# Transposing normalised row tiles by DMA instead of by TensorE in a hybrid decoder layer

## The edit

The unit `nb` (TensorE), the bank that it took in PSUM and the unit `ea` (ScalarE) are gone. A new unit `tr` has SyncE issue one transposing DMA for each tile, from XN to the tile's place in HT or H2T. The unit `ev` now comes once for four tiles: VectorE waits for their four transfers, then scales and shifts 512 columns at a time in place, in SBUF. H2T becomes one view; XN is free again when its transfer has landed; the norm units (`na`) move to other places in the order.

```diff
         if tc < 3:
-            for k, n in enumerate((3, 7, 10, 14)):
-                t = 4 * (tc + 1) + k
-                extra[n] = [("nb", t)] + ([("na", t + 1)] if t + 1 < NT else [])
+            for k, n in enumerate((1, 4, 7, 10)):
+                extra[n] = [("na", 4 * (tc + 1) + k)]
...
-        put((13.5, 17.5, 25.5, 29.5)[t], ("nb", t))
-        put(40.0 + t // 2, ("ea" if t % 2 else "ev", t))
+        put((9.5, 11.5, 19.5, 23.5)[t], ("tr", t))
+    put(40.0, ("ev", 0))
...
         if u[0] == "na":
             put(now, ("ns", u[1]))
             put(now + 1.8, ("xn", u[1]))
+            put(now + 2.0, ("tr", u[1]))
+            if u[1] % 4 == 3:
+                put(now + 6.5, ("ev", u[1] // 4))
...
-        H2T = [view(O_WIN + c * 4096, [128, 2048], BF16) for c in range(8)]
+        H2T = view(O_WIN, [128, 8, 2048], BF16)
...
-                        pe.wait_ge(s["v_ev"], n_ev(u[1]))
-                        if u[1] in (1, 2, 3):
-                            pe.wait_ge(s["a_ev"], 8 * ((u[1] + 1) // 2))
+                        pe.wait_ge(s["v_ev"], 8 * (tc + 1))
...
-                    pe.wait_ge(s["v_xn"], t + 1)
-                    freed(u)
-                    P = bank(BANK[u]).bitcast(BF16)
-                    for c in range(8):
-                        ins = pe.transpose(P[:, c * 128:(c + 1) * 128], XN[t % 2][:, c * 128:(c + 1) * 128], IDENT)
-                    ins.then_inc(s["pe_tr"], 1)
...
                     if t >= 2:
-                        dve.wait_ge(s["pe_tr"], t - 1)
+                        dve.wait_ge(s["d_t%d" % ((t - 2) % 8)], 16 * ((t - 2) // 8 + 1))
...
                 elif u[0] == "ev":
-                    t = u[1]
-                    tc, t4 = divmod(t, 4)
-                    dve.wait_ge(s["pe_tr"], t + 1)
-                    P = bank(BANK["nb", t]).bitcast(BF16)
...
+                    q = u[1]
+                    for t in range(4 * q, 4 * q + 4):
+                        dve.wait_ge(s["d_t%d" % (t % 8)], 16 * (t // 8 + 1))
...
                     for c in range(8):
-                        if t < 16:
-                            dst, a, b = HT[tc % 2][:, c, t4 * 128:(t4 + 1) * 128], A1, MODFM[:, c:c + 1]
+                        if q < 4:
+                            tile, a, b = HT[q % 2][:, c, :], A1, MODFM[:, c:c + 1]
                         else:
-                            dst, a, b = H2T[c][:, (t - 16) * 128:(t - 15) * 128], A2, MODFM[:, 24 + c:25 + c]
-                        dve.tensor_scalar(out=dst, in0=P[:, c * 128:(c + 1) * 128], scalar1=a[:, c:c + 1], scalar2=b,
+                            tile, a, b = H2T[:, c, (q - 4) * 512:(q - 3) * 512], A2, MODFM[:, 24 + c:25 + c]
+                        dve.tensor_scalar(out=tile, in0=tile, scalar1=a[:, c:c + 1], scalar2=b,
                                           op0=ALU.mult, op1=ALU.add).then_inc(s["v_ev"], 1)
...
                     sp.dma_start(out=X[t % 2], in_=Dm["x"][rows(t + 2), :]).then_inc(s["d_x%d" % (t % 2)], 16)
+                elif u[0] == "tr":
+                    t = u[1]
+                    sp.wait_ge(s["v_xn"], t + 1)
+                    if t < 16:
+                        if t >= 8:
+
+                            sp.wait_ge(s["pe_qk"], 8 * (t // 4 - 1))
+                        dst = HT[t // 4 % 2][:, :, t % 4 * 128:(t % 4 + 1) * 128]
+                    else:
+
+                        sp.wait_ge(s["pe_qk"], 32)
+                        dst = H2T[:, :, (t - 16) * 128:(t - 15) * 128]
+                    sp.dma_start(out=dst, in_=XN[t % 2], transpose=True).then_inc(s["d_t%d" % (t % 8)], 16)
```

More of the change, by code:

```diff
@@ L24 @@
     "d_stg", "d_x50", "d_x51", "d_x52", "d_x53", "d_o50", "d_o51", "d_o52", "d_o53", "d_wdn", "d_up0", "d_up1", "d_up2",
[1 row of a table removed]
-    "pe_me", "pe_tr", "pe_v", "pe_fg", "pe_qk", "pe_ss", "pe_cx", "pe_cc", "pe_cb", "pe_md", "pe_g", "pe_s", "pe_a",
[1 row of a table added]
+    "pe_me", "pe_v", "pe_fg", "pe_qk", "pe_ss", "pe_cx", "pe_cc", "pe_cb", "pe_md", "pe_g", "pe_s", "pe_a",
     "pe_o", "pe_u", "pe_y",
-    "a_cact", "a_ssq", "a_ln", "a_rstd", "a_ev", "a_e", "a_l", "a_sq", "a_rln", "a_rs", "a_xs", "a_bs", "a_p", "a_dl",
+    "a_cact", "a_ssq", "a_ln", "a_rstd", "a_e", "a_l", "a_sq", "a_rln", "a_rs", "a_xs", "a_bs", "a_p", "a_dl",
     "a_rd", "a_sc", "a_car", "a_silu",
@@ L78, in cost @@
     return {"h": 0.86, "v": 0.86, "fg": 0.86, "qk": 0.86, "cx": 0.86, "cc": 0.86, "cb": 0.86, "oa": 0.86, "o": 0.86, "fin": 0.22,
-            "nb": 0.6, "mod": 0.6, "g1": 0.5, "g2": 0.5, "me": 0.6, "u": 3.43, "ya": 4.3, "yb": 0.43, "y": 4.72}.get(u[0], 0.0)
+            "mod": 0.6, "g1": 0.5, "g2": 0.5, "me": 0.6, "u": 3.43, "ya": 4.3, "yb": 0.43, "y": 4.72}.get(u[0], 0.0)
 def attention_units(tc):
@@ L135, in tensor_order @@
         extra = {}
-        if tc == 0:
-            extra[0] = [("na", 4)]
         if tc < 3:
-            for k, n in enumerate((3, 7, 10, 14)):
-                t = 4 * (tc + 1) + k
-                extra[n] = [("nb", t)] + ([("na", t + 1)] if t + 1 < NT else [])
+            for k, n in enumerate((1, 4, 7, 10)):
+                extra[n] = [("na", 4 * (tc + 1) + k)]
         if tc in (1, 2):
@@ L164, in tensor_order @@
             outs.append(("pre",))
-        if t < 8:
-            outs.append(("nb", 16 + t))
     order += [("x5", 0)] + merge(outs, attention_units(3), 1.0)
@@ L180, in tensor_order @@
             order.append(("yb", hf, g) if g < 4 else ("y", hf, g))
[L181 to L185, removed]
+            if hf == 0 and 3 <= g <= 10:
+                order.append(("na", 24 + g - 3))
     return order
@@ L212, in build_sequence @@
         key = u[1:]
-        if u[0] == "nb":
-            put(now + 0.1, ("ev",) + key)
-        elif u[0] == "v":
+        if u[0] == "v":
             put(now + 0.1, ("vc",) + key)
@@ L273, in before @@
     return sum(1 for e in SEQ[:AT[u]] if e[0] == kind)
-def n_ev(t):
-    return 8 * (t // 2 + 1) if t < 4 else 16 + 8 * (t - 3)
 def product_done(idx):
@@ L327 @@
         _take(_u, _one(4, 5, 6, 7), [("v_me", _k)])
[L328 to L332, removed]
     elif _u[0] == "v":
@@ L536, in tensor_program @@
                         pe.wait_ge(s["a_cact"], 1)
+                        pe.wait_ge(s["d_kb"], 16)
                     pe.wait_ge(s["d_ada%d" % i], 16)
@@ L544, in tensor_program @@
                     ins.then_inc(s["pe_me"], 1)
-                elif u[0] == "nb":
-                    t = u[1]
-                    if t == 0:
-                        pe.wait_ge(s["d_kb"], 16)
-                    pe.wait_ge(s["v_xn"], t + 1)
-                    freed(u)
-                    P = bank(BANK[u]).bitcast(BF16)
-                    for c in range(8):
-                        ins = pe.transpose(P[:, c * 128:(c + 1) * 128], XN[t % 2][:, c * 128:(c + 1) * 128], IDENT)
-                    ins.then_inc(s["pe_tr"], 1)
                 elif u[0] == "h":
@@ L620, in tensor_program @@
                     if n == 0:
-                        pe.wait_ge(s["v_ev"], n_ev(23))
+                        pe.wait_ge(s["v_ev"], 48)
                     if n == 2 * NJ:
-                        pe.wait_ge(s["v_ev"], n_ev(31))
+                        pe.wait_ge(s["v_ev"], 64)
                     freed(u)
@@ L628, in tensor_program @@
                             ins = pe.matmul(P[:, t2 * 512:(t2 + 1) * 512], UPAN[idx % 3][:, kc, gv * 128:(gv + 1) * 128],
-                                            H2T[kc][:, hf * 1024 + t2 * 512:hf * 1024 + (t2 + 1) * 512],
+                                            H2T[:, kc, hf * 1024 + t2 * 512:hf * 1024 + (t2 + 1) * 512],
                                             start=kc == 0, stop=kc == 7)
@@ L674, in scalar_program @@
                     act.activation(out=RSTD[:, t:t + 1], in_=RSTD[:, t:t + 1], func=AF.Exp, scale=-0.5).then_inc(s["a_rstd"], 1)
[L675 to L679, removed]
-                    P = bank(BANK["nb", t]).bitcast(BF16)
-                    for c in range(8):
-                        act.activation(out=HT[0][:, c, t * 128:(t + 1) * 128], in_=P[:, c * 128:(c + 1) * 128], func=AF.Identity,
-                                       scale=A1[:, c:c + 1], bias=MODFM[:, c:c + 1]).then_inc(s["a_ev"], 1)
                 elif u[0] == "fe":
@@ L809, in vector_program @@
                 elif u[0] == "ev":
-                    t = u[1]
-                    tc, t4 = divmod(t, 4)
-                    dve.wait_ge(s["pe_tr"], t + 1)
-                    P = bank(BANK["nb", t]).bitcast(BF16)
-                    if t == 0:
+                    q = u[1]
+                    for t in range(4 * q, 4 * q + 4):
+                        dve.wait_ge(s["d_t%d" % (t % 8)], 16 * (t // 8 + 1))
+                    if q == 0:
                         dve.wait_ge(s["v_me"], 8)
                         dve.wait_ge(s["v_a1"], 1)
-                    if t < 16 and t4 == 0 and tc >= 2:
-                        dve.wait_ge(s["pe_qk"], 8 * (tc - 1))
-                    if t == 16:
```

(15 more changed lines are left out.)

## The program it belongs to

```python
mod = silu(c) @ W_ada + b_ada            # shift1, scale1, gate1, shift2, scale2, gate2
h   = rmsnorm(x, g1) * (1 + scale1) + shift1
q, k, v, fg, xin, bg, cg = split(h @ W_in)      # 8 heads of 64; 512 conv channels
q, k = rmsnorm(q), rmsnorm(k)                   # per head
F = cumsum(log_sigmoid(fg + b_forget))
attn = softmax(causal(q @ k.T / 8 + F[t] - F[s])) @ v
conv = bg * causal_dwconv3(cg * xin)
x   = x + gate1 * (concat(attn, conv) @ W_out)
h2  = rmsnorm(x, g2) * (1 + scale2) + shift2
u_gate, u_val = split(causal_dwconv3(h2 @ W_up))
out = x + gate2 * ((silu(u_gate) * u_val) @ W_down)
# each core: x (2048, 1024) float32, D_FF = 2816
```

## The kernel as it stood

| | |
|---|---|
| time, median of 3 runs | 983.67 us (983.21 to 984.17) |
| the profiled execution's own time | 982.12 us |
| its span (slowest of 8 cores; all 976.0 to 980.6) | 980.6 us |
| busy: TensorE | 874.0 us (89%) |
| busy: VectorE, ScalarE, GpSimd | 578.9, 465.6, 191.3 us |
| TensorE busy, 45 to 130 us | 66.68 of 85 us, granted clock 0.92 |
| TensorE busy, 130 to 330 us | 171.47 of 200 us, granted clock 0.97 |
| TensorE busy, 480 to 680 us | 200.00 of 200 us |
| DMA share, 0 to 45 and 45 to 130 us | 0.97 and 0.65 |
| evictions with scale and shift on VectorE (L828) | 240, mean 334 ns, 63.0 us |
| transfers into the arena from x (32, 512 KB each) | median 5.2 us from issue to landing |

### Profiler output for the unedited kernel

How to read it: one execution, slowest core, us unless ns; L and a number is a source line. 1 busy time by engine, 2 the same in 40 slices (tenths; PEclk the granted TensorE clock), 3 DMA queues, 4 the chain that set the end, 5 groups by cost and what they waited for, 6 DMA issues and landing times.

```text
span 980.6 us, 15227 instructions; the slowest of 8 cores (976.0 to 980.6 us)
## 1 busy us (share of the span) xinstructions
PE 874.0 (89%) x4640; PEld 410.8 (42%) x4640; DVE 578.9 (59%) x886; ACT 465.6 (47%) x686; POOL 191.3 (20%) x225
## 2 busy tenths in 40 slices
PE   1368788798989897989999999999999999999998
PEld 1224344344434343444444444444444444444443
DVE  4546765664554344445356878883765778778422
ACT  2324565568667776878724445452202444434000
POOL 3005123104102621000003333330001332331000
PEclk9989999899999999999999999999999999999999
DMA  9997155432202211823449877652624435431232
GB/s 174 182 201 142 45 97 86 88 79 49 38 22 54 67 44 44 212 100 119 151 121 211 152 121 126 117 99 58 217 92 110 84 66 86 65 66 22 75 141 86
DMA packets 29311, 100.63 MB, mean 103 GB/s; under 512 B 3248, under 2 KB 4528, under 8 KB 28848
## 3 DMA queue, kind: packets, MB, share of 16 engines
q0 software_dynamic: 13968, 47.98, 30.3%
q1 hardware_dynamic: 15264, 51.67, 16.0%
HBM read 129.78 MB, written 16.78 MB: 149 GB/s over the span
## 4 chain that ended last, share of the span: by engine, by line
PE 65%; DVE 11%; issue 9%; DMA 7%; ACT 6%; POOL 2%; ACTq 0%; DVEq 0%; POOLq 0%; SPq 0%
PE ps L628 23%; PE ps L529 16%; PE ps L645 15%; PE ps L594 5%; PE ps L611 5%; DMA arena<-w_v 4%; DVE arena L962 3%; DMA arena<-x 2%; DVE arena L965 2%; ACT arena L732 1%; DVE arena L828 1%; DVE arena L870 1%; ACT arena L669 1%; PE ps L553 1%; ACT arena L708 1%
## 5 line engine op out<-in xcount | busy, mean ns | idle before, releaser
L628 PE MATMUL ps<-arena 128*128 128x512 bf16 x1408 | 305.8, 379 | 2.5 <-DVE arena L965 2.5
L529 PE MATMUL ps<-arena 128*128 128x512 bf16 x1056 | 269.8, 391 | 29.7 <-DVE arena L870 14.6
L628 PEld LDWEIGHTS ps<-arena 128*128 128x128 bf16 x1408 | 137.4, 98 | 169.1 <-issue 4.7
L529 PEld LDWEIGHTS ps<-arena 128*128 128x128 bf16 x1056 | 101.1, 100 | 155.1 <-issue 56.0
L732 ACT ACTIVATE arena<-ps 128x1024 bf16<-128x1024 f32 (+2 forms) x160 | 140.7, 895 | 48.7 <-PE ps L598 28.3
L645 PE MATMUL ps<-arena 128*128 128x512 bf16 x704 | 155.2, 382 | 0.9 <-DVE arena L965 0.9
L962 DVE SCALAR_TENSOR_TENSOR arena<-ps,arena 128x1023 f32<-128x1023 f32 x88 | 112.6, 1279 | 61.1 <-POOL arena L1069 32.5
L761 ACT ACTIVATE arena<-ps,arena 128x1024 f32<-128x1024 f32 x88 | 96.2, 1108 | 54.3 <-PE ps L628 54.3
L965 DVE SCALAR_TENSOR_TENSOR arena<-ps,arena 128x1022 f32<-128x1022 f32 x88 | 112.8, 1281 | 9.5 <-DVE arena L962 0.5
L645 PEld LDWEIGHTS ps<-arena 128*128 128x128 bf16 x704 | 68.9, 98 | 83.5 <-issue 3.6
L594 PE MATMUL ps<-arena 128*128 128x512 bf16 (+1 forms) x320 | 89.0, 349 | 8.3 <-ACT arena L732 7.7
(11 more groups left out here) (84 smaller groups left out, 659.7 us busy)
## 6 DMA issues: line engine op xcount, KB each, us to landing
arena<-w_up POOLq DMA_DIRECT2D x44, 512.0 KB, 6.5
arena<-x SPq DMA_DIRECT2D x32, 512.0 KB, 5.2
arena<-w_ada POOLq DMA_DIRECT2D x24, 512.0 KB, 7.4
arena<-x1d SPq DMA_DIRECT2D x24, 512.0 KB, 4.5
x1d<-arena SPq DMA_DIRECT2D x16, 512.0 KB, 2.6
out<-arena SPq DMA_DIRECT2D x16, 512.0 KB, 2.8
arena<-w_down POOLq DMA_DIRECT2D x22, 256.0 KB, 8.2
arena<-w_out SPq DMA_DIRECT2D x8, 512.0 KB, 3.6
```

The costliest lines, as they stand in the source:

```text
L529: ins = pe.matmul(bank(BANK[u]), lhs, rhs, start=kc == 0, stop=kc == 7)
L628: ins = pe.matmul(P[:, t2 * 512:(t2 + 1) * 512], UPAN[idx % 3][:, kc, gv * 128:(gv + 1) * 128], H2T[kc][:, hf * 1024 + t2 * 512:hf * 1024 ...
```

## A guess before measuring

TensorE was taken to bound the kernel from 480 us on, before that a chain shared with VectorE and ScalarE, at the very start the weight loads. 983.7 - 22 + 19 + 9 = 990 us, range 976 to 1011.

## On the chip

New time over old: 1.0462, so slower.

The kernel takes 1029.22 us (median of 5 runs) against 983.67 us before: 1.0462 times as long, interval 1.0448 to 1.0476, or 45.5 us slower. The forecast was 990 us.

The account below looks back on a forecast made before the run.

Parts of the forecast that it names:

- TensorE gives up 28 x 0.45 us and its waits, VectorE its narrow evictions: Whole kernel: 12.6 us of transposes, some 6 us of TensorE's waits and perhaps 4 us of VectorE's chain saved; about 22 us.
- The cost of a wide pass: VectorE's scale and shift over four tiles: 64 passes, estimated at 0.3 to 0.5 us each, replace 240 evictions of 334 ns.
- SyncE's order holds tile 2's transpose back behind w_v: Start: transposes queue behind w_v's wait and x loads, so the forget gate's first exponential moves to about 85 us; 19 us lost.
- the case that I had priced: Start: the last of the first four transposes lands at about 72 us, its shift and scale come at 75.
- VectorE stands at the last tile of each four: After the start: transposes queue behind 512 KB x loads; five to seven waits of 1 to 2 us, about 9 us lost.
- The strongest way to the other side: Late start made up, only some 8 of 19 us remain, queue stalls hide: 975 us; chance of a faster kernel 0.28.
- The sum: Whole kernel: 983.7 - 22 + 19 + 9 = 990 us; chance of a slower kernel 0.62.

## Review

### Why the prediction was wrong

The main cause of the 45.5 us: the transposes of the first four tiles go through SyncE's DMA queue while GpSimd's queue loads the weights, and there they take up to 62.8 us to land, where a quiet one took 3.1 us. They run as pieces of 256 bytes, and the DMA engines give the two queues equal turns by packet (1179 to 1163 between 20 and 58 us, for 6.10 and 0.78 MB). The first projection matmul starts at 96.4 us in place of 46.0, and the first attention product at 158.3 us in place of 117.9. With tiles 0 to 7 transposed by TensorE again and all others still by DMA, the kernel was level with the one before (ratio 0.9951, interval 0.9899 to 1.0003; 979.75 us against 982.24 and 982.52). Of the 49.5 us between 1029.2 and 979.75, some 41 lie ahead of the first attention product (117.1 us in that kernel), and so in the start; some 9.5 lie in the attention stages (377.4 us in place of 386.9), and why tiles 4 to 7 are worth that much there is not shown.

Step by step:

- **TensorE gives up 28 x 0.45 us and its waits, VectorE its narrow evictions; gain 22 us.** Too large. What came is 9.0 us in the down projections and the second up projection: 8 x 0.45 = 3.6 us of transposes, 3.4 us of waits for a normalised tile, and about 2 us of clock, which was 0.94 in 30 us of the down projection before and 1.00 after. In the stages with attention, where 16 of the 28 groups lay (7.2 us), the kernel became longer. Of the waits, 5.8 us lay ahead of the exponential from whose shift the next step takes its 19 us, so they were counted twice. The cost of a wide pass was sized well: 2.67 us for eight, 0.33 us each, where one tile's eight evictions took 2.11 us.
- **SyncE's order holds tile 2's transpose back behind w_v; by the rate of the x loads the last one lands at about 72 us, and the forget gate's exponential moves from 66.21 to 85; 19 us lost.** This is the step that failed, and by its price. The exponential came at 106.65 us, 40.4 us later. I priced the transfers by bytes, half a MB at the rate of x loads whose pieces are 4 KB. What counts beside a busy queue is the number of pieces: 1056 for a 256 KB transpose. I had also overlooked that the norm of tile 2 needs tile 0's buffer, so VectorE stood from about 23 to 61 us, and the modulation matmuls behind it for 28.9 us. With the four transfers as plain copies in pieces of 2 KB, the first projection started at 80.8 us and the time was 1010.5 us. That is about the case that I had priced (75 us); the piece size is worth the difference to the changed kernel, 15.6 us of the start and 19 us of the time. As plain copies in pieces of 256 B they cost the same as the transposes, 1029.95 us.
- **VectorE stands at the last tile of each four; 9 us.** Right in kind, too small. VectorE waited 33.3 us at its four-tile passes, six times. The longest of these waits that reached TensorE held it for 8.9 us: tile 11's transpose shared the DMA engines with a 512 KB modulation panel and took 12.5 us to land. From the first attention product to the up projection the kernel is 13.7 us longer than before (386.9 for 373.2), although 7.2 us of transposes have left TensorE there. The granted clock was 0.90 in place of 0.97 in the stage of that wait; it was low already ahead of it (0.89), and the rest of the 13.7 us stays open.
- **The strongest way to the other side: the late start is made up, since the weights are all there, and the stalls hide.** Only the first half of that came, and in small: 10.0 of the 50.4 us were made up by the first attention product. The 40.4 us that were left had grown to 54.1 by the up projection, and the down projections brought them back to 45.0.
- **The sum.** From 990 us, the start was 21 us worse (40.4 in place of 19), and what follows lost 5 us (13.7 less 9.0) in place of gaining 13 (22 less 9): 990 + 21 + 18 = 1029. So the price of the transfers is somewhat more than half of the miss, and the attention stages are the rest.

Two rivals fell. That the two buffers for normalised tiles were the cause: with buffers of their own for tiles 2 and 3 the kernel took 1026.5 us, 2.7 us less. That only tiles 0 to 3 mattered: with these four back on TensorE it took 999.1 us, still 1.67% over before, in part because the transposes of tiles 4 and 5 then met the weights, and VectorE stood 11.9 us for tile 4's (the first attention product came 9.9 us late), in part by 14.5 us more in the attention stages. Splitting the weight loads in two halved the landing of the first transpose (23.4 us for 45), as equal turns would have it, but not the time (1030.8 us): the last transposes were free only when the weights were through. Not tried: issuing the transposes ahead of the x loads in SyncE's order, and holding the later weights back until the first tiles are through.

"Advanced Engine Details and Errata" of the Trainium skill, section "X-Bar Transpose (TRN2)", states that transposing DMAs are as fast as regular ones. The runs agree for a plain copy of equal pieces (65.4 against 62.8 us at worst). With other pieces they do not: a plain copy in 2 KB pieces landed in 26.2 us at worst.

### What to carry to other kernels

Price a DMA that shares the engines with another queue in turns, not bytes: its packets on each engine, times the time of one packet of each queue. A transfer cut into small pieces is cheap in a quiet stretch and many times as long beside large loads, so move such work to DMA only where the trace shows the queues quiet, and keep the old way for the first tiles. Then ask which in-order engine waits for its landing, and what of other work stands behind that wait.

### What the runs showed of the hardware

- DMA engines served two queues with equal numbers of packets over 38 us (1179 and 1163), with packets of 5.2 KB on average on one side (6.10 MB in 1179) and mostly 256 B on the other; with the weight packets halved the counts were again 2074 to 1936.
- A DMA transpose of 128 x 1024 bf16 within SBUF landed in 3.1 us at best, 5.1 in the median, 62.8 at worst beside the weight loads; beside a single 512 KB load it took 12.5 us.
- Beside the weight loads SyncE was held by the issue itself: 3.5 to 19.6 us for a transpose that otherwise took 1.24 us in the median, so also what is behind it in SyncE's program waits.
- VectorE's scale and shift in place took 407 ns for 128x512 bf16 in SBUF, a 128x128 block out of PSUM before 334 ns; eight in a row took 2.67 us against 2.11, for four times the elements.
